# Three attention blocks of a 512-token network: one query block at a time for both heads of a pair, in place of one head at a time

### What does this kernel compute?

```python
# b: latent attention, 96 channels for q and k, no bias
s = jnp.einsum('bqhd,bkhd->bhqk', qblk, k).astype(jnp.float32) * scale
p = jax.nn.softmax(s, -1)
return jnp.einsum('bhqk,bkhd->bqhd', p, v.astype(jnp.float32)).astype(v.dtype)
# a: dilated attention, three branches, 64 channels, a bias by distance
s = jnp.einsum('bgnqhd,bgnkhd->bgnhqk', qs, kw).astype(jnp.float32) * (hd ** -0.5) + bias
# d: neighbourhood attention, 64 channels, a bias by grid distance and a column mask
s = s + jnp.transpose(bias, (0, 2, 3, 1, 4))[None]
p = jax.nn.softmax(s.reshape(B, H, n_cb, NA_COLS, kr * kcw), -1).reshape(s.shape)
o = jnp.einsum('bhcqam,bacmhd->bcqhd', p, vblk.astype(jnp.float32))
```

### What does the change do?

The three attentions call a new function, `pair_attention`, whose step is one block of 128 queries of both heads; there are 16 steps. For a and d a score contracts over 64 partitions only, one head on partitions 0 to 63 and the other on 64 to 127, in alternating order; for b (96 channels) the two heads follow one another. The mix has the values stationary (128 tokens x 64 channels) and the turned probabilities moving (128 columns), the two heads alternating between PSUM partitions 0 to 63 and 64 to 127, so its result has channels on partitions. The factor one over the sum is spread to 128x512, turned by four transposes, copied and multiplied in once for each pair. ScalarE copies one head's turned probabilities and VectorE the other's. `tok_to_ch`, the zeros beside q and the division unit by unit are gone.

```diff
+copied_act, copied_dve = pcopied, weighed
...
-def tok_to_ch(src, tiles, take, extra_act=None):
-
-    with nc.Block() as block:
-        @block.tensor
-        def _(pe):
-            for k in range(tiles):
-                if k >= 4:
-                    pe.wait_ge(dve_took.sem, dve_took.done(k - 4))
-                for t in range(ST):
-                    last = nc.tensor.transpose(bank[k % 4][:, t * P:(t + 1) * P], src[:, t, k * P:(k + 1) * P], ident)
-                last.then_inc(turned.sem, 1)
...
+def tiled_operands(ctx, q_pair, k_pair, scale):
+
+    more_f, more = sb_both(ctx, "more_operands", [P, 4, S])
+    q_hi, q_lo = (lambda i: h_hi[:, i % 2, :]), (lambda i: h_hi[:, 2 + i % 2, :])
+    k_hi, k_lo = (lambda i: more[:, i % 2, :]), (lambda i: more[:, 2 + i % 2, :])
+
+    def part_on_act(act, i, n):
+        if n == 0:
+            act.activation(k_hi(i), k_pair(i), ACT.Copy).then_inc(rounded.sem, 1)
+        else:
+            act.activation(q_hi(i), q_pair(i), ACT.Copy, scale=scale).then_inc(rounded.sem, 1)
+
+    def part_on_dve(dve, i, n):
+        dve.wait_ge(rounded.sem, rounded.done(i * 2 + n))
+        if n == 0:
+            dve.tensor_tensor(k_lo(i), k_pair(i), k_hi(i).bitcast(F32), ALU.subtract)
...
+def pair_attention(ops, v_of, out_of, probs, probs_t, factor, biased=None, band=None, staged_first=False, beneath=None, each_pair=None,
+                   act_extra=None, dve_extra=None):
+
+    PAIRS, B = 4, 4
+    N = PAIRS * B
+    q_hi, k_hi, q_lo, k_lo = ops["parts"]
+    with ExitStack() as ctx:
+        negmax, den, recip = sb(ctx, "negmax", [P, 4]), sb(ctx, "den", [P, 2, 2 * B]), sb(ctx, "recip", [P, 2 * B])
+        spread = sb(ctx, "spread_factor", [P, S])
+        sc_ps, pt_ps, o_ps = bank[0:2] + bank[6:8], bank[2:4], bank[4:6]
+        scores_left = maxed if band is not None else exped
+        heads = [slice(0, 64), slice(64, 128)]
+
+        with nc.Block() as block:
+            @block.tensor
+            def _(pe):
+                def score(s):
+                    i, b = divmod(s, B)
+                    if b == 0:
+                        pe.wait_ge(staged.sem, staged.done(i))
+                    own = slice(b * P, (b + 1) * P)
+                    terms = ((q_hi, k_hi), (q_lo, k_hi), (q_hi, k_lo))
+                    if band is not None:
+                        pe.wait_ge(scores_left.sem, scores_left.freed(2 * s + 1, 4))
+                        for n, (q, k) in enumerate(terms):
+                            for m, hp in enumerate(heads):
+                                last = nc.tensor.matmul(sc_ps[(2 * s + m) % 4][:], q(i)[hp, own], k(i)[hp, :], start=n == 0, stop=n == 2)
+                                if n == 2:
+                                    last.then_inc(scored.sem, 1)
+                        return
+                    for m in range(2):
+                        pe.wait_ge(scores_left.sem, scores_left.freed(2 * s + m, 4))
+                        for n, (q, k) in enumerate(terms):
+                            last = nc.tensor.matmul(sc_ps[(2 * s + m) % 4][:], q(i)[:, m, own], k(i)[:, m, :], start=n == 0, stop=n == 2)
+                        last.then_inc(scored.sem, 1)
+
+                def turn(s):
+                    for m, copied in enumerate((copied_act, copied_dve)):
+                        pe.wait_ge(exped.sem, exped.done(2 * s + m))
+                        pe.wait_ge(copied.sem, copied.freed(s, 1))
+                        for t in range(ST):
+                            last = nc.tensor.transpose(pt_ps[m][:, t * P:(t + 1) * P], probs[:, (2 * s + m) % 4, t * P:(t + 1) * P], ident)
+                        last.then_inc(pturned.sem, 1)
+
+                def mix(s):
+                    i, b = divmod(s, B)
+                    if b == 0 and i >= 1:
+                        pe.wait_ge(factor_copied.sem, factor_copied.done(i - 1))
+                    if b == 0 and i >= 2:
+                        pe.wait_ge(outdone.sem, outdone.done(i - 2))
+                    pe.wait_ge(copied_act.sem, copied_act.done(s))
+                    pe.wait_ge(copied_dve.sem, copied_dve.done(s))
+                    for t in range(ST):
+                        for m, hp in enumerate(heads):
+                            last = nc.tensor.matmul(o_ps[i % 2][hp, b * P:(b + 1) * P], v_of(i, m, t), probs_t[:, (2 * s + m) % 4, t * P:(t + 1) * P],
+                                                    start=t == 0, stop=t == ST - 1)
+                    last.then_inc(mixed.sem, 1)
+
+                def turn_factor(i):
+                    pe.wait_ge(factor_spread.sem, factor_spread.done(i))
+                    if i >= 1:
+                        pe.wait_ge(outdone.sem, outdone.done(i - 1))
+                    for b in range(B):
+                        last = nc.tensor.transpose(o_ps[(i + 1) % 2][:, b * P:(b + 1) * P], spread[:, b * P:(b + 1) * P], ident)
+                    last.then_inc(factor_turned.sem, 1)
+
+                score(0)
+                score(1)
+                for s in range(N):
+                    turn(s)
+                    if s + 2 < N:
+                        score(s + 2)
+                    if s > 0:
+                        mix(s - 1)
+                        if s % B == 0:
+                            turn_factor(s // B - 1)
+                mix(N - 1)
+                turn_factor(PAIRS - 1)
+
+            @block.vector
+            def _(dve):
+                def peak(s):
+                    i, b = divmod(s, B)
+                    for m in range(2):
+                        u = 2 * s + m
+                        c = u % 4
+                        dve.wait_ge(scored.sem, scored.done(u))
+                        dve.wait_ge(exped.sem, exped.freed(u, 4))
+                        if band is not None:
+                            w0 = (3 - b) * P
+                            dve.tensor_tensor_reduce(biased[:, c, :], sc_ps[c][:], band(i, m)[:, w0:w0 + S], -1.0, 3.0e38,
+                                                     ALU.add, ALU.min, negmax[:, c:c + 1]).then_inc(maxed.sem, 1)
+                        else:
+                            dve.tensor_reduce(negmax[:, c:c + 1], sc_ps[c][:], AX, ALU.max, negate=True).then_inc(maxed.sem, 1)
+
+                def copy(s):
+                    dve.wait_ge(pturned.sem, pturned.done(2 * s + 1))
+                    dve.wait_ge(mixed.sem, mixed.freed(s, 2))
+                    dve.tensor_copy(probs_t[:, (2 * s + 1) % 4, :], pt_ps[1][:]).then_inc(copied_dve.sem, 1)
+
+                def spread_factor(i):
+                    dve.wait_ge(exped.sem, exped.done(2 * B * i + 2 * B - 1))
+                    if i >= 1:
+                        dve.wait_ge(factor_turned.sem, factor_turned.done(i - 1))
+                    dve.reciprocal(recip[:], den[:, i % 2, :])
+                    dve.drain()
+                    dve.tensor_copy(spread[:].rearrange("p (u c) -> p u c", c=64), recip[:].unsqueeze(2).broadcast_to([P, 2 * B, 64])).then_inc(factor_spread.sem, 1)
+
+                def finish(i):
+                    dve.wait_ge(mixed.sem, mixed.done(B * i + B - 1))
+                    dve.wait_ge(factor_copied.sem, factor_copied.done(i))
+                    dve.tensor_tensor(out_of(i), o_ps[i % 2][:], factor[:, i % 2, :], ALU.mult).then_inc(outdone.sem, 1)
+
+                if not staged_first:
+                    for n in range(2):
+                        ops["dve"](dve, 0, n)
+                peak(0)
+                peak(1)
+                for s in range(N):
+                    i, b = divmod(s, B)
+                    if b == 0 and i > 0:
+                        spread_factor(i - 1)
+                    copy(s)
+                    if s + 2 < N:
+                        peak(s + 2)
+                    if b < 2 and i + 1 < PAIRS:
+                        ops["dve"](dve, i + 1, b)
+                    if b == 1 and i + 1 < PAIRS and each_pair:
+                        each_pair(dve, i + 1)
+                        dve.drain()
+                    if b == 1 and i > 0:
+                        finish(i - 1)
+                    if dve_extra:
+                        for u in (2 * b, 2 * b + 1):
+                            dve_extra(dve, i, u)
+                spread_factor(PAIRS - 1)
+                finish(PAIRS - 1)
+
+            @block.scalar
+            def _(act):
+                def expo(s):
+                    i, b = divmod(s, B)
+                    for m in range(2):
+                        u = 2 * s + m
+                        c = u % 4
+                        act.wait_ge(maxed.sem, maxed.done(u))
+                        act.wait_ge(pturned.sem, pturned.freed(u, 4))
+                        act.activation(probs[:, c, :], biased[:, c, :] if band is not None else sc_ps[c][:], ACT.Exp, bias=negmax[:, c:c + 1],
+                                       scale=1.0 if band is None else -1.0, accum_out=den[:, i % 2, 2 * b + m:2 * b + m + 1]).then_inc(exped.sem, 1)
+
+                def copy(s):
```

(106 more changed lines are left out.)

### Where does the old version spend its time?

The page is one execution under the profiler, slowest core; times in us unless marked ns, Lnnn a source line. Parts: engine busy times, 40 slices in busy tenths (PEclk is TensorE's granted clock), DMA queues, the critical chain, the costliest instruction groups (busy, mean ns, idle before and its releaser), DMA issues. The chain is left out here.

```text
span 3591.0 us, 50869 instructions
## 1 busy us (share of the span) xinstructions
PE 3331.0 (93%) x21206; PEld 2719.1 (76%) x21206; DVE 2043.5 (57%) x2764; ACT 946.8 (26%) x1677; POOL 470.8 (13%) x369
## 2 busy tenths in 40 slices
PE   7999999999999999899979888999989789899998
PEld 6777788878778877688748886787868568688786
DVE  6555544553464454699856664424456565688734
ACT  2146200111432231222253441222110560100104
POOL 0000111010013552100034430000020000100001
PEclk9999999999999999999989999999999899999998
DMA  3211123232314543332200003222223202222222
GB/s 132 63 42 48 48 94 100 81 121 93 66 62 138 184 167 117 102 107 97 74 28 4 3 4 105 83 94 94 94 73 106 84 4 91 94 94 93 74 97 71
DMA packets 210404, 298.62 MB, mean 83 GB/s; under 512 B 32803, under 2 KB 111279, under 8 KB 210063
## 3 DMA queue, kind: packets, MB, share of 16 engines
q1 hardware_dynamic: 210190, 295.59, 24.8%
HBM read 291.25 MB, written 4.32 MB: 82 GB/s over the span
## 5 line engine op out<-in xcount | busy, mean ns | idle before, releaser
L457 PE MATMUL bank<-h_hi_cut,ring_hi_cut 128*128 128x512 f32 x1928 | 760.8, 395 | 37.5 <-PEq L745 12.8
L457 PE MATMUL bank<-h_hi_cut,ring_cut 128*128 128x512 f32 x1928 | 754.7, 391 | 0.0
L457 PE MATMUL bank<-h_cut,ring_hi_cut 128*128 128x512 f32 x1832 | 717.9, 392 | 0.0
L510 DVE CAST ring_hi_cut<-ring 128x4096 fp32r<-128x4096 f32 (+5 forms) x97 | 197.9, 2040 | 649.5 <-DMA ring<-in_ffn_w_gu 138.5
L457 PEld LDWEIGHTS bank<-h_hi_cut,ring_hi_cut 128*128 128x128 f32 x1928 | 364.4, 189 | 118.7 <-issue 29.5
L457 PEld LDWEIGHTS bank<-h_hi_cut,ring_cut 128*128 128x128 f32 x1928 | 364.1, 189 | 78.6
L457 PEld LDWEIGHTS bank<-h_cut,ring_hi_cut 128*128 128x128 f32 x1832 | 346.2, 189 | 74.5 <-issue 2.2
L512 DVE TENSOR_TENSOR ring_cut<-ring,ring_hi_cut 128x4096 fp32r<-128x4096 f32 (+5 forms) x97 | 380.6, 3923 | 7.3
L457 PE MATMUL bank<-hidden_cut,ring_hi_cut 128*128 128x512 f32 x848 | 325.6, 396 | 0.0
L457 PEld LDWEIGHTS bank<-hidden_cut,ring_hi_cut 128*128 128x128 f32 x848 | 160.3, 189 | 40.1 <-issue 1.2
L332 POOL TENSOR_TENSOR work<-work 128x512 f32<-128x512 f32 x35 | 52.7, 1505 | 1001.5 <-ACT work L316 1001.4
(11 more groups left out here) (633 smaller groups left out, 5998.2 us busy)
## 6 DMA issues: line engine op xcount, KB each, us to landing
ring<-in_ffn_w_gu SPq DMA_DIRECT2D x44, 1024.0 KB, 6.5
ring<-in_w_in SPq DMA_DIRECT2D x21, 2048.0 KB, 7.8
ada_w<-in_ada_w SPq DMA_DIRECT2D x12, 2048.0 KB, 8.1
ring<-in_w_up SPq DMA_DIRECT2D x22, 1024.0 KB, 6.4
ring<-in_w_ff_in SPq DMA_DIRECT2D x8, 2048.0 KB, 8.7
ring<-in_w_ff_out SPq DMA_DIRECT2D x8, 2048.0 KB, 7.9
ring<-in_ffn_w_down SPq DMA_DIRECT2D x8, 1536.0 KB, 6.6
ring<-in_w_out SPq DMA_DIRECT2D x6, 2048.0 KB, 7.8
```

Of the source, the lines that this page charges most:

```text
L457: last = nc.tensor.matmul(to, lhs, rhs, start=st and q == 0, stop=sp_ and q == len(parts) - 1)
L510: dve.tensor_copy(high, whole)
```

### How fast was the old version?

| what | value |
|---|---|
| median time (range of three) | 3586.97 us (3586.68 to 3587.43) |
| span of the profiled execution; its own time is not listed apart | 3591.0 us |
| busy PE / DVE / ACT over the span | 93% / 57% / 26% |
| mean granted TensorE clock | 0.963 |
| b: first score to first transpose of `tok_to_ch` | 212.1 to 282.8 us, next stage's first product at 286.9 |
| b, 218 to 280 us (62 us): PE / DVE / ACT busy, granted clock | 61.92 / 37.55 / 42.38 us, 1.00 |
| a: first score to first transpose of `tok_to_ch` | 301.9 to 372.5 us, projection starts at 375.9 |
| a, 301 to 372 us (71 us): PE / DVE / ACT busy, granted clock | 67.14 / 46.94 / 52.13 us, 1.00 |
| d: first score to first transpose of `tok_to_ch` | 945.9 to 1017.9 us, projection starts at 1021.4 |
| d, 948 to 1018 us (70 us): PE / DVE / ACT busy, granted clock | 65.83 / 49.20 / 51.48 us, 1.00 |
| granted clock from 1860.8 to 1864.0 us, in a later stage that works on 64x64 quadrants | 1.00 |

### What did the forecast say?

TensorE bounded the attentions before; afterwards VectorE would rule steps with staging and the score-to-copy chain the others. Savings of 18, 19.5 and 11 us less 4 us gave about 44 us: 3543 us, range 3524 to 3567.

### Did it help?

The edit saved 1.3% of the run time.

The kernel takes 3540.69 us (median of four, 3537.72 to 3543.39) where it took 3586.84: a ratio of 0.9871, 95% interval 0.9857 to 0.9885, so 46 us less.

What follows compares the result with a forecast made beforehand.

Steps and rivals of the forecast that it cites:

- Overlap: In all three attentions, row halves and column halves overlap as another stage's opposite quadrants do, whose records start 55 ns apart.
- The sum: Over the three attentions, savings of 18, 19.5 and 11 us less 4 us, about 44 us.
- a deduction of 4 us: Taken off the three attentions' savings for drains between the array's shapes and for irregular waits.
- which engine sets the pace: In the attentions' steps, VectorE rules those with staging, a chain the others; 3.1 us a step, 3.6 in latent attention.
- the chain of score, maximum, exponential and copy: Sets the pace of attention steps without staging; about 5 us over two steps.
- VectorE's imagined step: Two maxima and a copy, 2.1 us, plus staging, spreading and finishing, some 2.8 us for each pair of heads.
- The separate turning stage: Turning behind each attention, included in the 74, 75.5 and 74.8 us before; the slower case set its removal against shape changes.
- The way to a slower kernel: In the attentions, halves don't overlap and three shape changes a step cost 0.2 us each: 16 us more, 3603 us; slower 0.06.

### Why was the prediction right, and where it was not?

The main cause of the gain is that products of the two heads that lie in different halves of TensorE's array run side by side. With the same products put on one half, a step of the attentions with paired scores (the dilated and the neighbourhood attention) took 4.50 us of TensorE in place of 2.96, and the kernel 3597 us in place of 3541, above the 3587 us of before; some 14 of these 56 us are a lowered clock at the start of two stages. With the mixing alone on one column half it took 3569 us. So the column halves are worth 28 us, the row halves about 14, and hardly anything of the 46 us comes without them.

- **Overlap.** The forecast took it from another stage of the same kernel, where 32 records in opposite 64x64 quadrants started 55 ns apart at a granted clock of 1.00, and assumed that row halves and column halves do the same. They do: 16 mixing records of 128 columns take 1.03 us side by side and 1.90 us on one half, six scores 0.91 and 1.59. The Trainium skill, "TensorEngine Tiling (Array Packing)", section "Tiling Modes", lists 64x128 and 128x64 as two independent tiles each; the traces agree.
- **The sum.** 44 us were forecast, 46 came: 18 for the dilated attention against 16.5 measured, 19.5 for the neighbourhood attention against 16.7, 11 for the latent one against 13.3, and a deduction of 4 us that was meant for all three. That it came so near is in part luck: some 2 us of the latent attention's 13.3 are the granted clock of the profiled executions, and two errors, told next, cancelled.
- **The step that was wrong: which engine sets the pace.** The forecast had TensorE need 2.5 us for a step of the two masked attentions and said that this moves the bound: VectorE was to rule the steps in which it also prepares the next pair's operands, and the chain of score, maximum, exponential and copy the others, 3.1 us a step in all. In the steady part of the dilated attention TensorE is busy for 12.00 of 12 us, VectorE for 10.17, and a step is exactly turning, scoring and mixing, 2.96 us. TensorE's 2.5 us was short by some 0.5. Scoring was put at 0.7 us, although three products in a row already took 0.79 before, and took 0.91. Turning took 1.02 in place of 0.86 and mixing 1.03 in place of 0.9. The changes of the array's shape had been booked as part of a lump of 4 us for everything, while they come three times a step, at 0.14 to 0.17 us each: with one more in a step of the dilated attention it took 3.10 us in place of 2.96, with two more in one of the latent attention 3.78 in place of 3.45. The estimate of 3.1 us was near because VectorE's imagined step had about the length of TensorE's true one. That is luck. The Trainium skill, "TensorEngine Tiling (Array Packing)", section "Key Properties", says that changing the tiling mode drains TensorE, without a time; the gaps of 0.16 to 0.38 us in front of the weight loads agree with it.
- **Where VectorE and ScalarE do rule.** Mainly in the last pair of heads, where they also cut the next stage's weights, steps take up to 4.9 us; this is what kept the two masked attentions 1.5 to 3 us above the forecast. In the latent attention nothing of the kind stands beside, and its usual step was 3.45 us, not 3.6.
- **The separate turning stage.** The way to a slower kernel counted some 4 us an attention for its removal. From the start of the last mixing record to the projection it was 4.62 us in the dilated and in the neighbourhood attention before, and is 2.60 now, 2.0 us less. But the factor's turning takes 0.49 us of TensorE in each of three steps ahead of it, 1.5 us. So TensorE gains some 0.5 us an attention by it, not 4.
- **The way to a slower kernel.** The forecast gave 3603 us if the halves didn't overlap, with a change of shape at 0.2 us, a price for which it named no measurement. The kernel with everything on one half took 3597, but some 14 us of it are the lowered clock; at the full clock it would have been about level with the kernel before, less bad than feared.

### What carries over to other kernels?

Where contraction or output is 64 wide and two independent pieces exist, put them on different row or column halves: here it nearly halved the time of those products (1.90 to 1.03 us, 1.59 to 0.91). Let the two pieces alternate in the program; three products in a row for one half did no harm, eight cost half of the gain. Group all products of one shape, since each change of the array's shape cost 0.14 to 0.17 us. Before a group is moved forward, look at what else it waits for: here mixing ahead of the scores laid a wait of 0.77 us open. And once the array is quicker look at what the other engines have been given to do beside it.

### What did the runs show of the hardware?

- Products issued later for the other half of the array start ahead of earlier ones that wait for their own half. In the kernel with scores head by head, six products issued as three and three started as three pairs 10 ns apart, the third issued behind the fourth and fifth, as the records that raise the semaphore show; with mixing head by head the second head's first record started 5 ns behind the first head's fifth of eight. The Trainium skill, "TensorE: Matmul & The Clock Gate", section "Part 3: Packing small matmuls — row/col tiling", says that matmuls keep the order of the program in start and end; the starts measured here differ, and the step times (2.96 us with either order of the scores) bear them out. The measurement decides.
- A change between the shapes 128x128, 64x128 and 128x64 costs TensorE 0.14 to 0.17 us: two more a step lengthened it from 3.45 to 3.78 us, one more from 2.96 to 3.10.
- On one half the spacing is what a whole array would need: 0.109 us for 128 columns of a 4-byte record, whether 64 or 128 columns are stationary.
- With everything on one half TensorE was busy without a gap from 300.7 to 317 us, at the start of the dilated attention, and yet the granted clock fell at 302.7 us to 0.50, the lower of its two levels (1.2 and 2.4 GHz); before this it had been busy for 12.25 of 13.20 us at 1.00. With the mixing alone on one half, after the same 13.2 us (12.22 busy), it stayed at 1.00. At 316.3 us it was back. In the neighbourhood attention the fall came without DMA traffic (0.00 of its time), so the loads that run beside the dilated one are not its cause; what is, no run here shows.
